# A decoder layer's memory keys and values, taken into the norm and product stage of the cross queries

**Profile.** How to read it: one execution, slowest core, us unless ns; L and a number is a source line. 1 busy time by engine, 2 the same in 40 slices (tenths; PEclk the granted TensorE clock), 3 DMA queues, 4 the chain that set the end, 5 groups by cost and what they waited for, 6 DMA issues and landing times. The chain is left out here.

```text
span 2513.3 us, 32321 instructions
## 1 busy us (share of the span) xinstructions
PE 2267.5 (90%) x10746; PEld 1429.5 (57%) x10746; DVE 1292.2 (51%) x3062; ACT 451.7 (18%) x1078; POOL 153.2 (6%) x277
## 2 busy tenths in 40 slices
PE   6999999989667899999979999999796678999997
PEld 5745768554343788544366467675453437885443
DVE  2625443763344655556535344448532546565564
ACT  2302322551022000000032023225410320000000
POOL 0001112300000000000000011133000000000000
PEclk9999999699877999999989999996998779999999
DMA  5112242334311321344032222423433132123441
GB/s 218 70 63 98 74 130 81 88 134 146 151 59 58 143 101 67 115 167 168 34 156 70 67 94 84 131 81 86 170 118 135 59 128 104 70 80 135 167 156 53
DMA packets 83506, 270.86 MB, mean 108 GB/s; under 512 B 13977, under 2 KB 56282, under 8 KB 70818
## 3 DMA queue, kind: packets, MB, share of 16 engines
q1 hardware_dynamic: 64386, 213.63, 23.7%
q0 software_dynamic: 12544, 41.96, 5.2%
q10 hardware_dynamic: 6432, 13.36, 1.5%
HBM read 256.84 MB, written 20.40 MB: 110 GB/s over the span
## 5 line engine op out<-in xcount | busy, mean ns | idle before, releaser
L354 PE MATMUL ps<-ring,hT 128*128 128x512 f32 (+6 forms) x1216 | 334.9, 479 | 0.0
L354 PE MATMUL ps<-hT,ring 128*128 128x272 f32 x1280 | 306.4, 394 | 0.0
L354 PEld LDWEIGHTS ps<-hT,ring 128*128 128x128 f32 x1280 | 243.8, 191 | 50.3 <-issue 0.9
L354 PEld LDWEIGHTS ps<-ring,hT 128*128 128x128 f32 (+1 forms) x1216 | 170.0, 168 | 158.4 <-issue 147.7
L703 PE MATMUL ps<-ring 128*128 128x256 f32 x1024 | 252.3, 389 | 0.5 <-issue 0.5
L703 PEld LDWEIGHTS ps<-ring 128*128 128x128 f32 x1024 | 186.6, 191 | 47.3 <-issue 24.9
L2289 PE MATMUL ps<-hT,hn 128*128 128x512 f32 x384 | 175.6, 594 | 3.0 <-DVE hT L2324 3.0
L267 POOL DMA_DIRECT2D ring<-in_cx x128 | 68.9, 539 | 1383.4 <-issue 1383.4
L2302 ACT COPY scr<-ps 128x512 f32<-128x512 f32 x4 | 2.3, 585 | 833.4 <-PE ps L2289 833.4
L421 PE MATMUL ps<-cst,hn 128*128 128x128 f32 x272 | 50.2, 355 | 100.9 <-DVE hn L499 100.8
L2289 PEld LDWEIGHTS ps<-hT,hn 128*128 128x128 f32 x384 | 72.8, 190 | 95.7 <-issue 89.3
(11 more groups left out here) (408 smaller groups left out, 3315.3 us busy)
## 6 DMA issues: line engine op xcount, KB each, us to landing
ring<-in_wst SPq DMA_DIRECT2D x66, 2048.0 KB, 8.0
ring<-in_cx SPq DMA_DIRECT2D x128, 128.0 KB, 2.0
ring<-in_cx POOLq DMA_DIRECT2D x128, 128.0 KB, 2.3
ring<-in_kx POOLq DMA_DIRECT2D x128, 64.0 KB, 2.1
ring<-in_kx SPq DMA_DIRECT2D x128, 64.0 KB, 1.8
ring<-in_mkv SPq DMA_DIRECT2D x4, 2048.0 KB, 10.5
out_win_s<-in_win SPq DMA_DIRECT2D x16, 508.0 KB, 20.0
ring<-in_cT SPq DMA_DIRECT2D x2, 2048.0 KB, 8.0
```

Of the source, the lines that this page charges most:

```text
L354: ins = nc.tensor.matmul(bank[rows, 0:n], a, b, start=(m < groups), stop=(m >= len(mms) - groups))
```

**Starting point.**

| what | value |
|---|---|
| time, median of 3 runs | 2509.33 us (2505.7 to 2515.96) |
| the profiled execution's own time | 2514.96 us |
| its span in the profile | 2513.3 us |
| PE busy | 2267.5 us (90%) |
| PEld (weight loads, beside PE) | 1429.5 us (57%) |
| DVE busy | 1292.2 us (51%) |
| ACT busy | 451.7 us (18%) |
| HBM traffic over the span | 110 GB/s |
| granted TensorE clock, mean | 0.934 of full |

**Task.**

```python
D_MODEL, SEQ, DEPTH = 1024, 512, 2            # 512 prompt tokens and 8 * 4 sample tokens, two layers
XA_HEADS, XA_HD, N_MEM = 4, 64, 256
...
def rms_norm(x, g):
    xf = x.astype(jnp.float32)
    y = xf * lax.rsqrt(jnp.mean(xf * xf, axis=-1, keepdims=True) + EPS)
    return (y * g.astype(jnp.float32)).astype(x.dtype)
...
def memory_kv(mem, g, wkv, kn_g):
    B, M, _ = mem.shape
    z = (rms_norm(mem, g) @ wkv).reshape(B, M, 2, XA_HEADS, XA_HD)
    return jnp.stack([rms_norm(z[:, :, 0], kn_g), z[:, :, 1]], axis=2)

def cross_attn(xn, mkv, wq, qn_g, wo):
    B, T, _ = xn.shape
    q = rms_norm((xn @ wq).reshape(B, T, XA_HEADS, XA_HD), qn_g)
    s = jnp.einsum('bthd,bmhd->bhtm', q, mkv[:, :, 0]).astype(jnp.float32) * (XA_HD ** -0.5)
    p = jax.nn.softmax(s, axis=-1).astype(xn.dtype)
    o = jnp.einsum('bhtm,bmhd->bthd', p, mkv[:, :, 1])
    return o.reshape(B, T, XA_HEADS * XA_HD) @ wo
...
        # in each layer, after the mixer's output projection was added to xp and xs
        mkv_p = memory_kv(mem_prompt, norm_mem_g[l], xa_wkv[l], xa_kn_g[l])
        mem_p.append(mkv_p)
        xp = xp + cross_attn(rms_norm(xp, norm_xa_g[l]), mkv_p, xa_wq[l], xa_qn_g[l], xa_wo[l])
        xs = xs + cross_attn(rms_norm(xs, norm_xa_g[l]), cache_mem_kv[l], xa_wq[l], xa_qn_g[l], xa_wo[l])
        # then the MLP
```

**Patch.** The two memory tiles become tiles 0 and 1 of the norm and product stage of the cross queries, ahead of the five token tiles. The memory's gain gets a buffer of its own (`gain_m`) and is loaded just behind the memory, in the output projection's stage; the gain of the cross queries is loaded earlier, in the preparation stage. The turned memory goes to a buffer of its own (`memT`). The stage has three banks for products in place of four; the fourth, bank 7, takes the turned keys. The keys' head norm is done on VectorE (its root on ScalarE) behind product 2, their turn on TensorE behind product 4. The three earlier stages are gone. The store of the memory's keys and values is issued in the stage that turns the cross queries.

```diff
+        gain_m = arena[:, TT * ZW + KT * TOK + 2048:TT * ZW + KT * TOK + 3072]
+        memT = arena[:, 11700 + 512:11700 + 2560].rearrange("p (k t) -> p k t", k=KT)
...
-            act.dma_start(gain[:, :], g).then_inc(gain_ld[i], 16)
+            act.dma_start(gain_m if i == 2 else gain[:, :], g).then_inc(gain_ld[i], 16)
...
-            BANKS = 4
+            BANKS = 3 if memory else 4
...
-            turned = lambda ks, t: hT[:, ks, t * P:min(t * P + P, TOK)]
+            tokens = lambda t: memx[:, t, :] if t < memory else src[:, t - memory, :]
+            row_gain = lambda t: gain_m if t < memory else gain[:, :]
+
+            def turned(ks, t):
+                if t < memory:
+                    return memT[:, ks, t * P:t * P + P]
+                return hT[:, ks, (t - memory) * P:min((t - memory) * P + P, TOK)]
...
                 if gain_i:
                     dve.wait_ge(gain_ld[gain_i], 16)
+                    if memory:
+                        dve.wait_ge(gain_ld[2], 16)
...
             @block.scalar
             def _(act):
-                load_gain(act, l, 2)
+                load_gain(act, l, 1)
...
-        def memory_kv(l):
-            wt = slot("wkv").rearrange("p (k n) -> p k n", k=KT)
-            norm_gemm_stage("wkv", l, memx, MT, 2, [("wkv" if t == 0 else None,
-                                   token_products(t, tile_of(hT, t), KT, lambda k: wt[:, k, :], 512),
-                                   "ad"[t], copy_to(zm[:, t, :], 512), "wkv" if t == MT - 1 else None) for t in range(MT)],
-                            list(range(MT)))
...
             def load_memory(act):
                 act.dma_start(memx, din["mem"]).then_inc(mem_ld, 16)
+                load_gain(act, l, 2)
                 act.wait_ge(kv_st, 16 * KV_STORES)
...
         def cross_queries(l):
+            wkv = slot("wkv").rearrange("p (k n) -> p k n", k=KT)
             wq = slot("wqo")[:, 0:2048].rearrange("p (k n) -> p k n", k=KT)
-            norm_gemm_stage("wq", l, x[:, :, :], TT, 1, [("wqo" if t == 0 else None,
-                                  token_products(t, tile_of(hT, t), KT, lambda k: wq[:, k, :], 256), "d" if t == TP else "ad"[t % 2],
-                                  copy_to(zx[:, t, :], 256) if t < TP else sum_groups(zx[0:NS, TP, :], 256), None) for t in range(TT)], list(range(TT)),
-                            padding=zx[:, TP, :])
+            go, root, normed, turned, copied = [sem(f"memk_{n}") for n in ("squares", "root", "keys_ready", "turned", "copied")]
+            units = [("wkv" if t == 0 else None, token_products(t, tile_of(memT, t), KT, lambda k: wkv[:, k, :], 512), "ad"[t],
+                      copy_to(zm[:, t, :], 512), "wkv" if t == MT - 1 else None) for t in range(MT)]
+            units += [("wqo" if t == 0 else None, token_products(t, tile_of(hT, t), KT, lambda k: wq[:, k, :], 256),
+                       "d" if t == TP else "ad"[t % 2], copy_to(zx[:, t, :], 256) if t < TP else sum_groups(zx[0:NS, TP, :], 256),
+                       None) for t in range(TT)]
+            NORM, TURN = MT, MT + 2
+
+            def turn_keys(pe):
+                pe.wait_ge(normed, 1)
+                for e in range(2):
+                    for t in range(MT):
+                        a = (MT * e + t) * P
+                        ins = nc.tensor.transpose(ps[:, 7, a:a + P], zm[:, t, P * e:P * e + P], ident)
+                ins.then_inc(turned, 1)
+
+            def key_roots(act, link):
+                act.wait_ge(go, 1)
+                nc.scalar.activation(stat[:, 80:80 + MT * XH], stat[:, 48:48 + MT * XH], ACT.Sqrt).then_inc(root, 1)
+
+            def copy_keys(act, link):
+                act.wait_ge(turned, 1)
+                nc.scalar.copy(kmT, ps[:, 7, :].rearrange("p (e m) -> p e m", e=2)).then_inc(copied, 1)
+
+            def follow(evicted):
+                def norm_keys(dve, link):
+                    evicted(dve, MT - 1)
+                    head_norm(link, [(zm[:, :, 0:256].rearrange("p t (h d) -> p t h d", h=XH), pr("xk"), 0,
+                                      xsq[:, 0:512].rearrange("p (t h d) -> p t h d", t=MT, h=XH))], MT * XH, root, go, HD, 48)
+                    nc.vector.tensor_copy(stat[:, 41:42], stat[:, 40:41]).then_inc(normed, 1)
+                return {TURN: [turn_keys]}, {NORM: [key_roots], TURN: [copy_keys]}, {NORM: [norm_keys]}
+            norm_gemm_stage("wq", l, x[:, :, :], TT + MT, 1, units, list(range(TT + MT)), padding=zx[:, TP, :], follow=follow,
+                            memory=MT)
...
-            memory_kv(l)
-            head_norm_stage("memk", l, zm[:, :, 0:256].rearrange("p t (h d) -> p t h d", h=XH), pr("xk"),
-                            xsq[:, 0:512].rearrange("p (t h d) -> p t h d", t=MT, h=XH), lambda act: load_gain(act, l, 1))
-            turn_stage("memT", l, MT, lambda t: [zm[:, t, P * e:P * e + P] for e in range(2)], kmT,
-                       act_first=lambda act: store_memory(act, l))
             cross_queries(l)
             head_norm_stage("xprep", l, zx.rearrange("p t (h d) -> p t h d", h=XH), pr("xq"),
                             xsq.rearrange("p (t h d) -> p t h d", t=TT, h=XH), lambda act: load_gain(act, l, 3))
-            turn_stage("xqT", l, TT, lambda t: [zx[:, t, P * e:P * e + P] for e in range(2)], qxT, QSC)
+            turn_stage("xqT", l, TT, lambda t: [zx[:, t, P * e:P * e + P] for e in range(2)], qxT, QSC,
+                       act_first=lambda act: store_memory(act, l))
```

More of the change, by code:

```diff
@@ L378, in norm_gemm_stage @@
         def norm_gemm_stage(stage, l, src, tiles, gain_i, units, needs, act_first=None, act_last=None,
-                            padding=None, ones=None, follow=None, sums=None):
+                            padding=None, ones=None, follow=None, sums=None, memory=0):
             ssq, msq, rt, hn_ok, tp, ea, ed, prod = [sem(f"{stage}_{n}") for n in
@@ L398, in norm_gemm_stage @@
             bank = lambda i: ps[:, 4 + i % BANKS, :]
-            half_tile = lambda t, h: ps[:, 2 * (t % 2) + h, :].rearrange("p (k t) -> p k t", k=4)[:, :, 0:P if t < TP else NS]
-            turned = lambda ks, t: hT[:, ks, t * P:min(t * P + P, TOK)]
+            half_tile = lambda t, h: ps[:, 2 * (t % 2) + h, :].rearrange("p (k t) -> p k t", k=4)[
+                :, :, 0:P if t < TP + memory else NS]
+            tokens = lambda t: memx[:, t, :] if t < memory else src[:, t - memory, :]
[4 more added lines that the diff above has]
+                return hT[:, ks, (t - memory) * P:min((t - memory) * P + P, TOK)]
             def evicted(eng, i):
@@ L452, in square @@
                         act.wait_ge(ssq, t)
-                    nc.scalar.activation(ps[:, 6:8, :], src[:, t, :].rearrange("p (b c) -> p b c", b=2), ACT.Square,
+                    nc.scalar.activation(ps[:, 6:8, :], tokens(t).rearrange("p (b c) -> p b c", b=2), ACT.Square,
                                          accum_out=stat[:, t:t + 1]).then_inc(ssq, 1)
@@ L498, in rows @@
                         dve.wait_ge(tp, 2 * t - 2)
-                    nc.vector.scalar_tensor_tensor(out=hn[:, t % 2, :], in0=src[:, t, :],
-                                                   scalar=stat[:, 32 + t:33 + t], in1=gain[:, :],
+                    nc.vector.scalar_tensor_tensor(out=hn[:, t % 2, :], in0=tokens(t),
+                                                   scalar=stat[:, 32 + t:33 + t], in1=row_gain(t),
                                                    op0=ALU.mult, op1=ALU.mult).then_inc(hn_ok, 1)
@@ L572, in add_to, with head_norm @@
             return lambda link, eng, bank: nc.vector.tensor_tensor(dst, bank[:, 0:n], dst, ALU.add)
-        def head_norm(link, heads, nh_total, act_go, dve_go, width):
+        def head_norm(link, heads, nh_total, act_go, dve_go, width, base=0):
             for v, _, c, scratch in heads:
@@ L578, in head_norm @@
                 link(nc.vector.tensor_tensor(scratch, v, v, ALU.mult))
-                link(nc.vector.tensor_reduce(stat[:, c:c + t * h].rearrange("p (t h) -> p t h", t=t), scratch,
+                link(nc.vector.tensor_reduce(stat[:, base + c:base + c + t * h].rearrange("p (t h) -> p t h", t=t), scratch,
                                              AX.X, ALU.add))
-            nc.vector.tensor_scalar(stat[:, 0:nh_total], stat[:, 0:nh_total], 1.0 / width, EPS, ALU.mult,
+            nc.vector.tensor_scalar(stat[:, base:base + nh_total], stat[:, base:base + nh_total], 1.0 / width, EPS, ALU.mult,
                                     ALU.add).then_inc(dve_go, 1)
```

**Estimate beforehand.** A serial chain between the memory's and the cross queries' matmuls was taken as the bound: 14.96 us saved less about 4.0 put back, 11 us a layer, 22 in two, so 2509.3 - 22 = 2487 us, range 2479 to 2495.

**After the run.** Change in run time: -1.3%.

The changed kernel took 2478.98 us (median of 5 runs, 2474.3 to 2490.44) against 2515.23 us for the kernel before (5 runs, 2505.7 to 2516.77): ratio 0.987, 95% interval 0.9846 to 0.9894. The profiled execution took 2490.44 us, the slowest of its five, with a span of 2488.8 us.

A forecast was written before the change was run, and what follows sets the result against it.

The forecast's parts named there:

- 11 us a layer: In each of two layers, 14.96 us saved between the products less 4.0 us put back; 22 us in all.
- the 14.96 us between the products: From the memory's last matmul to the first of the cross queries: 14.96 us without products, all removed in each layer.
- two turns of a tile: Put back on TensorE's path in the merged stage: two turns, 0.87 us each.
- the turn of the keys: Put back on TensorE's path in the merged stage: half as many turns as a tile, about 0.44 us.
- a wait for the last square: New wait before product 2, whose bank the squares write: some 1.8 us, partly hidden by the turn, so 1.5 us.
- The keys' norm on VectorE: Four passes of 0.69 us and small ones, fitting just under a tile and its product; given 0.3 us.
- The memory's gain: Its load, issued right behind the memory at 1911.90 us, ends before the first row needs it, even at 8.70 us.
- The loads that follow: Loads behind the change had room before; no cost was put on them.
- the 8.70 us load of the cross queries' gain: Load into the shared buffer between memory and cross queries, claimed the longest piece of the serial chain, 8.70 us.
- The rival: Merged stage at half clock throughout: some 28 us a layer lost against 11 saved, about 2543 us; chance of slower 0.02.

**Why the prediction was right, and where it missed.**

**The main cause.** The gain is the time that TensorE stood without products between the memory's and the cross queries' matmuls. In the second layer the gap from the memory's last product to the first query product fell from 14.96 to 2.26 us, with a turn of 0.87 us now standing between the memory's own two products. The stretch from the memory's first square to the cross queries' head norm fell from 60.50 to 46.98 us in the first layer and from 58.41 to 47.18 us in the second, 24.75 us of some 2510, and that alone is a ratio of 0.990. Between the two profiled executions all the rest of the program together changed by 0.25 us. The prediction said 11 us a layer, 22 us in all and 2487 us; measured were 2478.98 us (ratio 0.987, 0.9846 to 0.9894), at the lower edge of the range of 2479 to 2495, and in a second measurement 2487.35 us (0.9912, 0.989 to 0.9935). With ten dummy squares put ahead of the stretch, which lengthened it again by 20.5 us in the two layers, the ratio was 0.9976 (0.9956 to 0.9996), so most of the gain was gone.

**What was right.** The prediction said that the 14.96 us between the products go and that about 4.0 us come back: two turns of a tile, the turn of the keys, a wait for the last square, and something for the keys' norm. In the second layer these came back: a turn of 0.87 us between the memory's two products, 2.26 us from the second of them to the first query product (a turn and the wait for the last square), and 0.44 us for the turn of the keys, 3.57 us together. With the first query product 0.23 us longer (3.69 for 3.46) and the memory's products 0.09 us shorter, that leaves 11.25 us, against 11.23 in the windows. The wait for the last square, put at 1.5 us, was 1.38 us in the timeline; with the squares written to other memory and this wait left out, the stretch lost 1.9 us a layer more. The keys' norm on VectorE, put at 0.3 us, cost nothing that the chain shows: the turn and the product behind it follow without a gap. With the keys' norm and turn back in stages of their own, 5.22 and 4.77 us a layer returned. The memory's gain, which the prediction had landing in time, landed at about 1904.3 us and was not needed before 1915.99. The loads that follow were said to have room, and the trace shows no engine waiting for one: the attention stretch behind, up to the MLP, took 71.45 and 71.55 us, 71.66 and 71.19 before.

**What was mis-sized.** The prediction read the second layer alone and doubled it. In the first layer 13.52 us went, not 11: there VectorE had waited 2.27 us for the load of the cross queries' gain instead of 1.15, the first turns took 3.65 us instead of 3.31, and the first query product took 4.39 us where the later ones take 3.62. Over those turns and that product the granted clock was 0.50 and 0.84, against 0.57 and 1.00 in the second layer; why it came up later there stays open.

**What was misread.** The prediction named the 8.70 us load of the cross queries' gain as the longest piece of the serial chain. It was the last to end, not the cause: with the load moved and nothing else, the stretch lost 3.29 us in the first layer and 0.94 us in the second, and the ratio was 0.998 (0.9966 to 0.9994). The gap between the products in the second layer was then still 14.25 us: 6.45 us for the keys' norm, their turn and the stage ends, and 7.80 us from the first square of the tokens to the first query product, in which the next stage fills its pipeline. In the kernel before, this work ran beside the load and was nearly as long. The sum was not touched by the misreading, since it was taken from the gap between products and not from the load.

**The rival.** The prediction's way to end slower was that the longer stage stays at half the clock throughout, which would cost some 28 us a layer. It did not come: the mean granted clock of the stretch rose, from 0.80 and 0.82 to 0.89 and 0.88, and the query products but the first took 3.46 us as before.

**The rest.** By its ratio the first measurement lies 32.7 us under the kernel before, where the stretch gives 24.75. In two profiled executions of the changed kernel the stretch took the same time within 0.25 us, and 9.2 us of the 10.5 us between their spans lay in other code, the same in both: 3.14 us ahead of the stretch and 6.08 us between the layers. That is enough for the remaining 8 us, and the second measurement does not have them; that it was this in the first measurement's own runs is not shown. That the second measurement comes within 0.4 us of the predicted 2487 is in part luck: the runs of the changed kernel scattered from 2474.3 to 2495.34 us, and the traces give 24.75 us and not 22.

**What to carry to other kernels.**

Two short serial stages between two matmul stages cost nearly all their length, ends included, and the stage behind them fills its pipeline anew (6.45 and 7.80 us here); as extra tiles and jobs of one pipelined stage they cost a few turns and one wait. Measure the gap from product to product, and not the piece that the chain of waits names last: a load that runs beside other serial work is worth only the time by which it ends later. Read every pass of a loop, since the same code differed by 2 us between the two layers here.

**What the runs showed of the hardware that was not expected.**

The attention stretch behind the change, from the cross queries' head norm to the MLP, with the same 250 matmuls, took from 70.6 us (mean granted clock 0.73) to 76.3 us (0.65) in these kernels. In the traced execution of the kernel that writes its squares to other memory it took 73.42 and 76.25 us, and so gave back more than the 1.9 us a layer that this kernel had won ahead of it. With 56 dummy turns put into the idle time at the start of the stretch, the clock stood at 0.50 for ten whole microseconds in the middle of the attention in the first layer, where TensorE was busy without a break by the profile, and at 1.00 in the same place in the second layer of the same execution. The stretch took 77.41 and 71.53 us, against 71.45 and 71.55 without the turns; 1.14 us of it is that the turns outlasted the idle time. What sets the clock there stays open; no run here changed the density of the attention's own matmuls.

Two executions of one kernel differed by 6.08 us in a stretch of some 1110 us, between the two layers' stages, that does the same work. The Trainium skill, in "TensorE: Matmul & The Clock Gate", section "What's actually happening", tells that the number of matmuls at the lower clock changes from run to run of one kernel. The trace agrees in kind: TensorE's busy time for the same 4951 matmuls of that stretch was 1041.98 and 1038.25 us, at mean granted clocks of 0.95 and 0.96.
